# Pieces of group B product by product, FFNs that begin with three products side by side, and the input's squares taken tile by tile

## The diff under test

Five edits. (1) Group B computes a q piece in three steps, a k piece in two and a v piece in four, one product for each, spread over steps 4 to 15 and 20 to 31 of a head; each half of a head takes two q pieces, one k and one v piece, and VectorE evicts a piece one step after its last product. VectorE's reciprocal and final multiplication of group B come at steps 9 and 15 of the next group. (2) Each FFN begins with three products of the first half side by side (gate 0, up 0, gate 1), which share each chunk of hT. (3) ScalarE squares each tile of x from PSUM right beside its copy, and TensorE adds up each tile. (4) The first two weight loads wait for tiles 0 to 3 and 4 to 7 of x. (5) Group C's final steps come two or three steps sooner.

```diff
 def pieces(h):
-    first = [("q", h + 1, u) for u in range(4)] if h < 7 else []
-    second = [("k" if h % 2 == 0 else "v", h // 2 + 1, n) for n in range(4)] if h < 6 else []
-    at = (4, 7, 10, 13), (20, 23, 26, 29)
+    halves = [[], []]
+    for a in range(2):
+        for u in range(2):
+            if h < 7:
+                halves[a].append(("q", h + 1, 2 * a + u))
+            if h < 6:
+                halves[a].append(("k" if u == 0 else "v", h // 2 + 1, h % 2 * 2 + a))
...
+PARTS = {"q": 3, "k": 2, "v": 4}
+        _parts = [(_a, j, j == len(_xs) - 1) + x + (c,) for j, x in enumerate(_xs) for c in range(PARTS[x[0]])]
+        _lo, _n = (1, 15) if (_h, _a) == (0, 0) else (18, 14) if _h == 0 else (4 + 16 * _a, 12)
+        for _i, _x in enumerate(_parts):
+            _step = _lo + _i * _n // len(_parts)
+            PIECES[_h, _step].append(_x)
...
-NSS_AT = {AC_END[g] + 27: g for g in range(9, 22, 2)}
+NSS_AT = {AC_END[g] + 25: g for g in range(9, 22, 2)}
...
+                    if np_ < 2:
+                        for tt in range(4 * np_, 4 * np_ + 4):
+                            w.wait_ge("xin%d" % (tt % 8), T.at("xin%d" % (tt % 8), tt))
...
+    def tile_sums(tt):
+        th = tt // 8
+        if tt % 8 == 0:
+            slot(("n", 0, th), 2 + th)
+        w.wait_ge("sq", T.at("sq", (0, tt)))
+        for c in range(8):
+            ins = e.matmul(t.SL[2 + th][:, tt % 8 * 128:(tt % 8 + 1) * 128], t.ones, t.sq[tt % 4][:, c * 128:(c + 1) * 128],
+                           start=(c == 0), stop=(c == 7))
...
+    def side_by_side(m, n_):
+        b = n_ % 2
+        s0, s1, s2 = slot(("g", n_, 0, 0)), slot(("u", n_, 0, 0)), slot(("g", n_, 1, 0))
+        if m:
+            ss(m, 15)
+        for c in range(8):
+            w.wait_ge("h", T.at("h", (m, 0, c)))
+            for s, key, wc in ((s0, ("g", n_, 0, 0), t.wgu[b][:, 0, c, 0:128]), (s1, ("u", n_, 0, 0), t.wgu[b][:, 1, c, 0:128]),
+                               (s2, ("g", n_, 1, 0), t.wgu[b][:, 0, c, 128:256])):
+                for n in range(2):
+                    ins = e.matmul(t.SL[s][:, n * 512:(n + 1) * 512], wc, t.hT[:, c, n * 512:(n + 1) * 512],
+                                   start=(c == 0), stop=(c == 7))
...
# ScalarE, load of x
+            e.activation(t.sq[tt % 4], t.SL[s], AF.Square).then_inc(*T.up("sq", (0, tt)))
             e.copy(t.xT[:, :, tt * 128:(tt + 1) * 128], t.SL[s].rearrange("p (c t) -> p c t", c=8)).then_inc(
                 *T.free(s, ("x", tt)))
-    for k in range(8):
-        square(0, k)
...
# VectorE, group B
-            if i >= 18 and i % 16 == 5:
+            if i >= 18 and i % 16 == 9:
                 recip("b", l, i // 16 - 1)
-            if i >= 18 and i % 16 == 12:
+            if i >= 18 and i % 16 == 15:
...
# VectorE, group C
-            if (g := ended(i, 12, 8, 23)) is not None:
+            if (g := ended(i, 10, 8, 23)) is not None:
                 recip("ac", l, g)
-                if (g := ended(i, 18 + 2 * step, 8, 23)) is not None:
+                if (g := ended(i, 15 + 2 * step, 8, 23)) is not None:
                     final_c(l, g, step)
-            if (g := ended(i, 25, 8, 22)) is not None and g % 2:
+            if (g := ended(i, 23, 8, 22)) is not None and g % 2:
-            if (g := ended(i, 31, 8, 22)) is not None and g % 2:
+            if (g := ended(i, 29, 8, 22)) is not None and g % 2:
```

More of the change, by code:

```diff
@@ L310, in pieces @@
 def pieces(h):
-    first = [("q", h + 1, u) for u in range(4)] if h < 7 else []
-    second = [("k" if h % 2 == 0 else "v", h // 2 + 1, n) for n in range(4)] if h < 6 else []
-    at = (4, 7, 10, 13), (20, 23, 26, 29)
-    if h == 0:
[L317 to L324, removed]
+    halves = [[], []]
[5 more added lines that the diff above has]
+                halves[a].append(("k" if u == 0 else "v", h // 2 + 1, h % 2 * 2 + a))
+    if h == 0:
+        q0, k0, q1, v0 = halves[0]
+        halves = [[("v", 0, 2), ("v", 0, 3), ("q", 0, 2), ("q", 0, 3), q0, q1], halves[1] + [k0, v0]]
+    return halves
+PARTS = {"q": 3, "k": 2, "v": 4}
+PIECES, ENDED = collections.defaultdict(list), collections.defaultdict(list)
+for _h in range(8):
+    for _a, _xs in enumerate(pieces(_h)):
+        _parts = [(_a, j, j == len(_xs) - 1) + x + (c,) for j, x in enumerate(_xs) for c in range(PARTS[x[0]])]
[3 more added lines that the diff above has]
+            PIECES[_h, _step].append(_x)
+            if _x[6] == PARTS[_x[3]] - 1:
+                ENDED[_h, _step].append(_x[:6])
 RES = 8
 C0 = next(i for i, x in enumerate(AC_SEQ) if x[0] == "c")
-NSS_AT = {AC_END[g] + 27: g for g in range(9, 22, 2)}
+NSS_AT = {AC_END[g] + 25: g for g in range(9, 22, 2)}
 def pt_of(i):
@@ L666, in freed @@
         w.wait_ge("free%d" % s, T.at("free%d" % s, key))
+    def tile_sums(tt):
[6 more added lines that the diff above has]
+                           start=(c == 0), stop=(c == 7))
+        ins.then_inc(*T.up("ssd", (0, tt)))
     def transposes(lo, hi):
         for tt in range(lo, hi):
-            s = slot(("x", tt))
+            s = slot(("x", tt), ((0, 1, 3), (0, 1, 2))[tt // 8][tt % 8 % 3])
             w.wait_ge("xin%d" % (tt % 8), T.at("xin%d" % (tt % 8), tt))
@@ L674, in transposes @@
             ins.then_inc(*T.up("full%d" % s, ("x", tt)))
+            if tt > lo:
+                tile_sums(tt - 1)
+        tile_sums(hi - 1)
     def ss(m, k):
@@ L685, in ss @@
         ins.then_inc(*T.up("ssd", (m, dc, th)))
+    def side_by_side(m, n_):
[10 more added lines that the diff above has]
+                                   start=(c == 0), stop=(c == 7))
+                if c == 7:
+                    ins.then_inc(*T.up("full%d" % s, key))
     def ffn(l, which):
@@ L697, in ffn @@
                 first = g == 0 and p == 0
+                if first:
+                    side_by_side(m, n_)
                 for j, th in unit_order(first):
@@ L700, in ffn @@
                         transposes(8, 16)
-                        for k in range(8, 16):
-                            ss(0, k)
                     for g_, nm in ((0, "g"), (1, "u")):
+                        if first and (j, th) in ((0, 0), (1, 0)) and (nm, j) != ("u", 1):
+                            continue
                         key = (nm, n_, j, th)
@@ L713, in ffn @@
                         ins.then_inc(*T.up("full%d" % s, key))
-                        if m and first and (nm, j, th) == ("g", 0, 0):
-                            ss(m, 15)
             for dc in range(8):
@@ L794, in latents, with q_part, k_part, v_part @@
             proj(("cq", l, 1, ci), m, wq, ci * 128, 1)
-    def q_piece(l, h, u, o):
+    def q_part(l, h, u, c, o):
         w.wait_ge("ln", T.at("ln", ("cq", l, u // 2, 2)))
[L799 to L803, removed]
+        return e.matmul(o, t.wqc[:, c, h, :], t.cqn[:, c, u * 512:(u + 1) * 512], start=(c == 0), stop=(c == 2))
+    def k_part(l, p, n, c, o):
         w.wait_ge("ln", T.at("ln", ("ckv", l, n // 2, 1)))
-        for c in range(2):
[L807 to L817, removed]
+        return e.matmul(o, t.wukv[:, c, p * 256:p * 256 + 128], t.ckvn[:, c, n * 512:(n + 1) * 512],
+                        start=(c == 0), stop=(c == 1))
+    def v_part(l, p, n, kk, o):
+        w.wait_ge("ln", T.at("ln", ("ckv", l, n // 2, 1)))
+        kt = 4 * n + kk
+        for c in range(2):
+            ins = e.matmul(o[:, kk * 128:(kk + 1) * 128], t.ckvn[:, c, kt * 128:(kt + 1) * 128],
+                           t.wukv[:, c, p * 256 + 128:(p + 1) * 256], start=(c == 0), stop=(c == 1))
         return ins
@@ L826, in first_pair @@
         for u in range(2):
-            ins = q_piece(l, 0, u, t.SL[s][:, u * 512:(u + 1) * 512])
+            for c in range(3):
+                ins = q_part(l, 0, u, c, t.SL[s][:, u * 512:(u + 1) * 512])
         ins.then_inc(*T.up("full%d" % s, key))
@@ L833, in first_pair @@
             for j in range(2):
-                ins = k_piece(l, 0, 2 * a + j, t.SL[s][:, j * 512:(j + 1) * 512])
+                for c in range(2):
+                    ins = k_part(l, 0, 2 * a + j, c, t.SL[s][:, j * 512:(j + 1) * 512])
             ins.then_inc(*T.up("full%d" % s, key))
@@ L838, in first_pair, with pieces_b @@
         for n in range(2):
-            ins = v_piece(l, 0, n, t.SL[s][:, n * 512:(n + 1) * 512])
+            for kk in range(4):
+                ins = v_part(l, 0, n, kk, t.SL[s][:, n * 512:(n + 1) * 512])
         ins.then_inc(*T.up("full%d" % s, key))
[L842 to L852, removed]
+    def pieces_b(l, h, step):
+        for part, j, last, kind, x, n, c in PIECES[h, step]:
+            s = 3 - part
+            if j == 0 and c == 0:
+                slot(("pp", l, h, part), s)
+            if j >= 2 and c == 0:
+                w.wait_ge("pev", T.at("pev", (l, h, part, j - 2)))
+            o = t.SL[s][:, j % 2 * 512:j % 2 * 512 + 512]
+            ins = (q_part if kind == "q" else k_part if kind == "k" else v_part)(l, x, n, c, o)
+            if c == PARTS[kind] - 1:
```

(33 more changed lines are left out.)

## The computation

```python
def reference(x, ...):
    for l in range(2):
        x = x + 0.5 * swiglu(rmsnorm(x, g1[l]), wg, wu, wd)      # FFN, D_FF = 2816
        p = rmsnorm(x, gm[l]) @ w_in                             # 1024 -> 2208 columns
        # A: 4 heads, dilated window attention, three dilations
        # B: 8 heads, latent attention
        q = rmsnorm(cq) @ w_uq       # 384 -> 8 heads x 96, rope on 32 of them
        kv = rmsnorm(ckv) @ w_ukv    # 256 -> 8 heads x (64 key, 64 value)
        out_b = softmax(q k^T * 96**-0.5) v
        # C: 4 heads, softmax1 - lambda * softmax2, ALiBi, head-wise rmsnorm
        x = x + concat(out_a, out_b, out_c) @ w_out[l]
        x = x + 0.5 * swiglu(rmsnorm(x, g2[l]), ...)             # FFN
    return rmsnorm(x, g)
```

## The kernel as it stood

| what | value |
|---|---|
| median of 3 runs | 3708.27 us (3707.34 to 3910.26) |
| profiled execution's own time | 3702.9 us |
| its span, slowest core | 3701.1 us |
| cores | 3695.7 to 3701.1 us, granted clock 0.979 to 0.982 |
| TensorE busy | 3536.0 us (96%) |
| ScalarE busy | 1608.2 us (43%) |
| VectorE busy | 1569.6 us (42%) |
| TensorE's share of the chain that ended last | 83% |

### Profiler output for the unedited kernel

How to read it: one execution, slowest core, us unless ns; L and a number is a source line. 1 busy time by engine, 2 the same in 40 slices (tenths; PEclk the granted TensorE clock), 3 DMA queues, 4 the chain that set the end, 5 groups by cost and what they waited for, 6 DMA issues and landing times.

```text
span 3701.1 us, 46387 instructions; the slowest of 8 cores (3695.7 to 3701.1 us)
## 1 busy us (share of the span) xinstructions
PE 3536.0 (96%) x16888; PEld 1522.9 (41%) x16888; DVE 1569.6 (42%) x1857; ACT 1608.2 (43%) x1722; POOL 262.9 (7%) x324
## 2 busy tenths in 40 slices
PE   6999999999989999999999999999998999999998
PEld 3444444434423334444434444443353333444444
DVE  4443437551467753121231212575306777412114
ACT  4100127986578862101121011489937888210012
POOL 0000011000100000000000000200001000010000
PEclk8999999999989999999999999999998999999999
DMA  6344342011222301343224413500122223033334
GB/s 135 63 62 60 61 47 12 18 27 29 70 54 72 63 16 23 36 44 39 24 36 47 45 23 35 43 13 16 35 58 66 51 50 61 4 38 34 43 40 109
DMA packets 309147, 166.83 MB, mean 45 GB/s; under 512 B 177536, under 2 KB 290688, under 8 KB 308608
## 3 DMA queue, kind: packets, MB, share of 16 engines
q0 software_dynamic: 238048, 108.15, 23.4%
q1 hardware_dynamic: 70880, 55.73, 5.4%
HBM read 227.60 MB, written 18.15 MB: 66 GB/s over the span
## 4 chain that ended last, share of the span: by engine, by line
PE 83%; DVE 5%; ACT 4%; issue 4%; DMA 3%; SPq 0%; POOL 0%; ACTq 0%; DVEq 0%; POOLq 0%
PE ps L710 33%; PE ps L731 16%; PE ps L878 6%; PE ps L899 5%; PE ps L747 4%; PE ps L1043 4%; PE ps L1067 3%; PE ps L1009 2%; PE ps L1019 2%; ACT arena L1297 2%; PE ps L921 2%; DVE ps L1745 1%; DVE arena L1461 1%; ACT arena L1250 1%; PE ps L800 1%
## 5 line engine op out<-in xcount | busy, mean ns | idle before, releaser
L710 PE MATMUL ps<-arena 128*128 128x512 bf16 x5632 | 1240.0, 382 | 26.8 <-DVE arena L1461 26.8
L710 PEld LDWEIGHTS ps<-arena 128*128 128x128 bf16 x5632 | 549.3, 98 | 716.1 <-issue 63.1
L1174 ACT ACTIVATE arena<-ps 128x1024 f32<-128x1024 f32 x176 | 180.1, 1023 | 1335.1 <-PE ps L710 1335.1
L731 PE MATMUL ps<-arena 128*128 128x512 bf16 x2816 | 615.9, 379 | 0.0
L1489 DVE TENSOR_TENSOR arena<-arena,ps 128x1024 bf16<-128x1024 f32 x176 | 214.5, 1220 | 841.7 <-PE ps L710 841.5
L1297 ACT ACTIVATE arena<-ps 128x1024 bf16<-128x1024 f32 x528 | 509.7, 1022 | 88.1 <-DVE ps L1745 57.9
L1250 ACT ACTIVATE arena<-ps 128x1024 bf16<-128x1024 f32 x512 | 496.7, 1021 | 48.4 <-PE ps L878 44.8
L731 PEld LDWEIGHTS ps<-arena 128*128 128x128 bf16 x2816 | 275.6, 98 | 332.2
L1745 DVE SCALAR_TENSOR_TENSOR ps<-arena,ps 128x1024 f32<-128x1024 f16 x256 | 313.8, 1227 | 138.9 <-PE ps L1009 137.2
L1503 DVE SCALAR_TENSOR_TENSOR arena<-ps,arena 128x1024 f32<-128x1024 f32 x128 | 156.7, 1224 | 467.9 <-PE ps L731 467.9
L878 PE MATMUL ps<-arena 96*128 96x512 bf16 x1024 | 303.8, 378 | 6.1 <-ACT arena L1250 1.8
(11 more groups left out here) (139 smaller groups left out, 2359.7 us busy)
## 6 DMA issues: line engine op xcount, KB each, us to landing
arena<-ffn_w_gate POOLq DMA_DIRECT2D x44, 512.0 KB, 8.5
arena<-ffn_w_up POOLq DMA_DIRECT2D x44, 512.0 KB, 11.4
arena<-i_dist POOLq DMA_DIRECT2D x34, 512.0 KB, 4.8
arena<-i_den SPq DMA_DIRECT2D x64, 256.0 KB, 3.5
arena<-ffn_w_down POOLq DMA_DIRECT2D x32, 384.0 KB, 7.3
arena<-ffn_w_down POOLq DMA_DIRECT2D x32, 320.0 KB, 6.1
i_dist<-arena SPq DMA_DIRECT2D x68, 128.0 KB, 1.7
arena<-x SPq DMA_DIRECT2D x16, 512.0 KB, 17.5
```

The source lines that it names most:

```text
L710: ins = e.matmul(t.SL[s][:, n * 512:(n + 1) * 512], t.wgu[b][:, g_, c, j * 128:(j + 1) * 128], t.hT[:, c, tq * 512:(tq + 1) * 512], start= ...
L731: ins = e.matmul(t.SL[s][:, n * 512:(n + 1) * 512], t.wd[b][:, fcl, :], t.aT[:, fcl, th * 1024 + n * 512:th * 1024 + (n + 1) * 512], start ...
```

## Forecast, written ahead of the run

The prediction took TensorE to bound the kernel nearly everywhere, leaving only its gaps to gain. Group B 18 (14 plus 4 from FFN rounding aside) is not used: FFNs 18, start 8 and group B 14 made 40 us, hence 3668 us, range 3648 to 3688.

## On the chip

The edit cost 0.64% of the run time.

| | before | after |
|---|---|---|
| median | 3707.81 us | 3731.03 us (3730.5 to 3733.21, 4 runs) |
| ratio, 95% interval | | 1.0064 [1.0047, 1.0082] |
| profiled execution, slowest core | 3701.1 us | 3729.1 us |
| cores | 3695.7 to 3701.1 us | 3703.7 to 3729.1 us |

The kernel became slower by 0.64%, where 1.1% faster was forecast. Ratios here compare undisturbed runs only; a median can lie a little higher where disturbed runs are among its runs.

The account below looks back on a forecast made before the run.

Parts of the forecast that it names:

- group C's earlier steps: Final softmax steps of group C, placed two or three steps sooner: claimed to bring about 0.
- FFN beginnings: Three products side by side at each of four FFN starts: 4 to 5 us each, 18 us in all.
- Start: Kernel start: squares between the copies and weights held back let hT's scalings begin 7 to 10 us sooner, gaining 8 us.
- Group B: Pieces spread evenly: half heads of 16.4 us against 17.2, twelve in two layers, 18 us less 4, so 14 us.
- The give-back: Group B: 4 us lost because the last v piece ends on step 31 and the next head's scores await its eviction.
- The rival: Pieces ending on a half's last step make TensorE wait some 2 us at 28 boundaries: 3724 us; no separate chance given.

## Review

### Why the prediction was wrong

The forecast was 3668 us, 40 us faster; measured were 3731.03 us, 23 us slower, at a ratio of 1.0064. The step that failed is the sentence that group C's earlier steps bring about 0.

**Main cause: group C's final steps come too soon after their reciprocal.** The reciprocals of the softmax sums go from VectorE through a DRAM buffer and back, broadcast to 64 partitions. The change cut the way between reciprocal and first multiplication from six steps to five. VectorE adds a bias only in every second step, so on its own timeline that took off two steps' time: it had 6.1 us in a case with the old steps and 4.05 us in one with the new. The store and the load take 1.4 and 3.5 us in the median, 4.9 together, and took 7.1 us in one slow case. VectorE works in order, so it waited 57.3 us in 27 of the 32 cases (4.1 us in 8 before), the bias additions behind it were late, and ScalarE and TensorE with them. Group C took 299 to 309 us per layer instead of 286 to 289. With group C's old steps put back and all else changed, the kernel took 3687.05 us (0.9956 of before); with the sooner steps alone in the kernel before, 3733.0 us (1.0090). With the reciprocal left sooner and the multiplications, squares and head norm put back it took 3687.31 us: distance is the cause, not the reciprocal's place (squares and head norm had no run of their own; that the multiplication is what costs is read from its waits). The Trainium skill (DMA: Bandwidth & Descriptors, Anatomy of one DMA) gives about 2.0 us of fixed cost to a transfer issued by GpSimd. No run here shows that cost by itself; the two transfers of this case are issued by SyncE and measured the 1.4 and 3.5 us above (4 KB and 256 KB written).

**FFN beginnings: right.** Three products side by side were put at 4 to 5 us for each of four FFNs, 18 in all. Measured: 4.3, 4.1 and 4.4 us for the last three, and 4.5 at the first (6.6 as the mean of the cores), in which the start is included.

**Start: nearly all of its 8 us missing.** The input of the first product was forecast 7 to 10 us sooner and came 10.9 us sooner, at 31.36 for 42.23 us. But the sum took the weights as present: held back behind x they came so late that the first product began at 43.38, where it had begun at 43.66 before. Start and first FFN together gave 4.5 us (6.6 as the mean of the cores), where 8 and 4 to 5 were forecast. With the weights not held back, in a kernel with the final steps of groups B and C put back, the first product began 5.2 us sooner, and 1.5 of them were left at the first down-projection (means of the cores).

**Group B: 14 us gain forecast, 7.4 us lost.** The forecast counted a half head with pieces as 17.2 us before and 16.4 after, for twelve in each of the two layers; that makes 19 us (put at 18). Where nothing stalled, first halves did take 16.4, but second halves 16.5 to 17.0. With the final steps of groups B and C put back, a whole head took 33.5 us instead of 34.5 (mean of heads 1 to 5), and the forecast had 32.8. So the steady gain is 1.0 us per head and not 1.6. The give-back was put at 4 us for the last v piece and was far more, from three places. VectorE's final multiplication, now six steps after its reciprocal instead of seven, waits for its broadcast, with the eviction that the next head needs behind it: 18.4 to 19.0 us for the half before heads 2, 4 and 6, and 17.3 to 17.4 with the old steps. The last pieces end on step 30 or 31: 17.8 to 19.3 us before head 7 over the cores, 16.3 with the pieces packed into fewer steps. And in head 0 VectorE is so far behind with evictions that it copies the accumulators late: 20.3 to 23.2 us instead of 17.3, with either spread. With group B's and group C's final steps both at their old places the kernel took 3679.58 us (0.9937), and with the pieces packed closer as well 3673.14 us (0.9927, with an interval that overlaps the former).

**The rival** named a slower kernel, 3724 us, by waits of TensorE of some 2 us for VectorE at all 28 boundaries of group B, 56 us. Its number lies near the measured 3731 us by luck: TensorE's waits for the last piece's eviction were 12.7 us in 6 places, group B's whole share is 7.4 us, and group C's is about 40.

### What to carry to other kernels

When a fixed program step follows a round trip (reciprocal, store, broadcast load, multiplication), read the distance in microseconds on the waiting engine's own timeline, and compare it with the transfers' time from issue to landing: here already the median trip of 4.9 us was longer than the 4.05 us left, and the slow ones were longer than 6.1. In an in-order engine a consumer placed one step too soon holds up everything behind it, while one placed a few steps too late cost nothing here. When a stage's input is made ready sooner, check every other operand of its first instruction: here weights held back to favour the input let the first product begin at 43.4 us, as before, though its input came 10.9 us sooner. When work moves between stretches, compare the stretches together: half heads seemed to gain 1.1 us each, whole heads gained 1.0. Work spread evenly up to a boundary also moves its last eviction to that boundary.

### What the hardware showed

Short waits can cost TensorE more than their length, by the granted clock (windows: stretch, its length, busy us and count of PE, PEld, DVE, ACT, POOL, then PEclk, the mean granted clock as a share of full speed, DMA share, GB/s; the kernel before, then the changed one, group C of the first layer):

```profile
1050.00:1337.00 287.00, 266.16 (x1274) 87.03 (x1273) 214.35 (x235) 252.16 (x268) 16.95 (x24) 0.98 0.26 56
```

```profile
1051.00:1360.00 309.00, 275.01 (x1276) 88.16 (x1276) 214.73 (x237) 253.66 (x268) 16.95 (x24) 0.94 0.23 52
```

The same work was done at a mean granted clock of 0.94 instead of 0.98, and TensorE was busy 8.9 us longer (275.01 for 266.16): the clock fell to the lower level six times, each at or right after a wait of TensorE of 2.1 to 5.1 us, and once in the kernel before, after a wait of 1.6 us. Over the whole kernel the time at the lower level was 148 us per core before, 163 after, 132 with group C's steps back and 121 with group B's too, as means over the cores. A 512-column matmul took 0.42 us there for 0.216 at the upper level, so the 31 us between 163 and 132 make some 15 of the 40 us that group C's steps cost, an estimate. The clock does not fall after every such wait. In the changed kernel, after TensorE's wait of 1.98 us before head 2, it stayed up:

```profile
740.00:744.00 4.00, 2.02 (x11) 0.71 (x8) 1.91 (x2) 1.91 (x3) 0.00 (x0) 1.00 0.00 0
744.00:748.00 4.00, 3.98 (x18) 1.45 (x17) 1.22 (x1) 4.00 (x5) 0.00 (x0) 1.00 0.02 3
```

And of 16 equal waits of 2.53 us in group B's head 0, with group B's and group C's final steps at their old places, 9 were followed by the lower level and 7 were not; the 16 steps took 21.6 to 21.8 us in the one case and 20.3 in the other. The Trainium skill (TensorE: Matmul & The Clock Gate, The HAM clock gate) describes the levels as 1.2 GHz when idle and 2.4 GHz when busy; the trace agrees on the two levels, with 0.42 us per 512-column matmul while the clock was down after a wait (four from 1111.04 to 1112.72 us in the changed kernel) and 0.216 us otherwise.

The cores also lay further apart: with the sooner steps 25 us in the profiled execution (3703.7 to 3729.1) and 13 to 19 us in the three others, before 5.4 us in the profiled one, and with group C's steps back 12 us (3675.7 to 3687.6). That the waits for the broadcast do this is not shown.
